# Nine reorderings of VectorE and TensorE work in the later stages of a two-block transformer kernel

**Profile.** The page is one execution under the profiler, slowest core; times in us unless marked ns, Lnnn a source line. Parts: engine busy times, 40 slices in busy tenths (PEclk is TensorE's granted clock), DMA queues, the critical chain, the costliest instruction groups (busy, mean ns, idle before and its releaser), DMA issues.

```text
span 1824.9 us, 21904 instructions
## 1 busy us (share of the span) xinstructions
PE 1800.5 (99%) x8508; PEld 1464.4 (80%) x8510; DVE 879.2 (48%) x1218; ACT 623.1 (34%) x913; POOL 532.5 (29%) x340
## 2 busy tenths in 40 slices
PE   9999999999999999999999999999999999999999
PEld 8877778888888887788888888877677888888877
DVE  5556563333334756553333334479665432333357
ACT  4344522122222335422222223334645332221244
POOL 1222255141325521054142325423122220210233
PEclk9999999999999999999999999999999999999999
DMA  6322222222222234235222322322122222232222
GB/s 205 106 90 76 75 79 95 98 99 92 92 93 99 85 115 130 90 113 126 94 92 92 108 98 85 117 81 70 56 78 97 97 101 92 92 109 87 104 92 93
DMA packets 36609, 177.70 MB, mean 97 GB/s; under 512 B 4504, under 2 KB 11448, under 8 KB 17464
## 3 DMA queue, kind: packets, MB, share of 16 engines
q1 hardware_dynamic: 35360, 175.06, 28.6%
q10 hardware_dynamic: 1176, 1.63, 0.7%
HBM read 161.99 MB, written 3.67 MB: 91 GB/s over the span
## 4 chain that ended last, share of the span: by engine, by line
PE 86%; DVE 9%; ACT 2%; issue 1%; POOL 1%; DMA 1%; SPq 0%; DVEq 0%; ACTq 0%; POOLq 0%
PE ps L548 22%; PE ps L550 22%; PE ps L549 22%; PE ps L592 3%; PE ps L602 3%; PE ps L591 3%; DVE wlo L1690 1%; PE ps L804 1%; PE ps L766 1%; PE ps L815 1%; DVE idx_score L2133 1%; PE ps L972 1%; DVE top L2131 1%; PE ps L982 1%; PE ps L614 1%
## 5 line engine op out<-in xcount | busy, mean ns | idle before, releaser
L1690 DVE TENSOR_TENSOR wlo<-raw,whi 128x2048 fp32r<-128x2048 f32 x135 | 330.2, 2446 | 309.0 <-ACT whi L1204 308.6
L548 PE MATMUL ps<-xb,whi 128*128 128x512 f32 (+1 forms) x996 | 388.3, 390 | 2.4 <-ACT probs L1265 0.9
L550 PE MATMUL ps<-xb,wlo 128*128 128x512 f32 (+1 forms) x996 | 386.3, 388 | 0.0
L549 PE MATMUL ps<-xb,whi 128*128 128x512 f32 (+1 forms) x996 | 386.2, 388 | 0.0
L1204 ACT ACTIVATE whi<-raw 128x2048 fp32r<-128x2048 f32 x144 | 274.9, 1909 | 326.0 <-PE ps L550 249.3
L548 PE MATMUL ps<-xa_hi,whi 128*128 128x512 f32 x788 | 308.9, 392 | 1.7 <-DVE wlo L1690 1.0
L550 PE MATMUL ps<-xa_hi,wlo 128*128 128x512 f32 x788 | 307.0, 390 | 0.0
L549 PE MATMUL ps<-xa_lo,whi 128*128 128x512 f32 x788 | 306.9, 389 | 0.0
L548 PEld LDWEIGHTS ps<-xb,whi 128*128 128x128 f32 x996 | 187.1, 188 | 45.0 <-issue 6.3
L550 PEld LDWEIGHTS ps<-xb,wlo 128*128 128x128 f32 x996 | 187.1, 188 | 38.4
L549 PEld LDWEIGHTS ps<-xb,whi 128*128 128x128 f32 x996 | 187.1, 188 | 37.6
(11 more groups left out here) (328 smaller groups left out, 2419.3 us busy)
## 6 DMA issues: line engine op xcount, KB each, us to landing
raw<-wst SPq DMA_DIRECT2D x149, 1024.0 KB, 4.9
stage<-qk_raw SPq DMA_DIRECT2D x32, 128.0 KB, 2.4
h<-xT SPq DMA_DIRECT2D x4, 512.0 KB, 7.4
mla_qn<-q_nope SPq DMA_DIRECT2D x8, 256.0 KB, 2.7
mla_v<-v_tok SPq DMA_DIRECT2D x8, 256.0 KB, 2.7
outT<-h SPq DMA_DIRECT2D x7, 256.0 KB, 2.0
bias_scratch<-bias_rows ACTq DMA_DIRECT2D x1, 1536.0 KB
raw<-wst SPq DMA_DIRECT2D x2, 512.0 KB, 6.1
```

The source lines that it names most:

```text
L548: pe.matmul(out, lhs_hi, rhs_hi, start=first, stop=False)
L549: pe.matmul(out, lhs_hi, rhs_lo, start=False, stop=False)
L550: return pe.matmul(out, lhs_lo, rhs_hi, start=False, stop=last)
L1690: dve.tensor_tensor(wlo[slot][:, :], raw[slot][:, :], whi[slot][:, :].bitcast(F32), ALU.subtract).then_inc(wlo_done, 1)
```

**Timings so far.**

- time, median of 3 runs: 1826.29 us (1826.1 to 1826.35)
- the profiled execution: its own time, span: 1826.71 us, 1824.9 us
- TensorE (PE) busy: 1800.5 us, 99%
- VectorE (DVE), ScalarE (ACT), GpSimd (POOL) busy: 879.2, 623.1, 532.5 us
- granted TensorE clock: 1.00 of full speed in every stretch
- PE and DVE busy in 700:750 (latent attention): 49.08 and 29.69 of 50 us
- PE and DVE busy in 1200:1250 (index scores, top-k rounds): 48.57 and 46.38 of 50 us
- PE and DVE busy in 1250:1300 and 1300:1350 (attention of the second block): 46.89 and 41.02; 48.11 and 28.75 of 50 us
- PE busy in 1800:1824.9 (last stretch): 20.99 of 24.9 us

**Task.**

```python
def mla_attention(hn, w_dq, q_norm_g, w_uq, w_o, k_nope, k_rope, v, cos, sin):
    cq = rms_norm(hn @ w_dq, q_norm_g)
    q = (cq @ w_uq).reshape(B, S, H, MLA_NOPE + MLA_ROPE)
    ...
        p = jax.nn.softmax(s, axis=-1)
        return jnp.einsum('bhqk,bkhe->bqhe', p.astype(v.dtype), v)
...
def second_block(x, p, rel_bias, ...):
        z = rmsnorm(x, g_mix_pre[i]) @ w_in[i]
        (a_in, a_c, a_b, pv, cq, ck, cv, iq, ik, iw, dq, dk, dv) = jnp.split(z, split_at, axis=-1)
        ya = short_conv_mixer(a_in, a_c, a_b, conv_w[i])
        yb = pool_mixer(pv, pool_w[i], pool_scale[i])
        yc = dsa_mixer(heads(cq), heads(ck), heads(cv), ...)      # top-k keys by an index score
        yd = moba_mixer(heads(dq), heads(dk), heads(dv), ...)
        mix = jnp.concatenate([ya, yb, yc, yd], axis=-1) @ w_out[i]
        x = x + rmsnorm(mix, g_mix_post[i])
        f = swiglu(rmsnorm(x, g_ffn_pre[i]), w_gate_up[i], w_down[i])
        x = x + rmsnorm(f, g_ffn_post[i])
        gate = jax.nn.sigmoid(rmsnorm(x, g_ple[i]) @ w_ple_gate[i])
        x = x + gate * (p[i] @ w_ple_proj[i])
```

**Patch.** Nine places, in the order of the diff. (1) Latent attention on TensorE: in the first head's step the scores of tile 2 of the next head stand ahead of the first head's transposes. (2) The weighted sum of the last head stands after the first two contraction steps of the output projection `wo_b`. (3) In `proj(1)` the four tiles are made one at a time, with `stat` after half of tile 1 and `broadcast` after half of tile 2; they stood before tile 2 and before tile 3. (4) `mean_square(3)` stands ahead of the three `x_lo` of `cq`. (5) The two `ck2` tiles are taken one top-k round earlier. (6) In steps 2, 4 and 6 of the attention of the second block `lo` stands after `mix_lo` and `take_scaled`; it stood before them. (7) The first `lo` of stage `w_out` stands after the fourth of eight scalings of h; it stood after the eighth. (8, 9) The second half of `lo_halves(c + 2)` stands ahead of the wait for `rstd_f` and of the raw tiles' scaling, in the gate/up stage and in the last stage.

```diff
--- before.py
+++ after.py
@@ -984,15 +984,20 @@
                 mm.then_inc(o_done, 1)
 
             def mla_step(par, n, scores=True):
+                ready = lambda j, i: (pn_done, 4 * n + j + 1)
                 if scores:
+                    first = isinstance(n, int) and n == 0
                     mla_scores(1 - par, n + 1, (0, 1))
-                transposes(mla_probs[par], lambda j, i: (pn_done, 4 * n + j + 1), HEADS + n, (0, 1, 2))
-                if scores:
-                    mla_scores(1 - par, n + 1, (2,))
-                transposes(mla_probs[par], lambda j, i: (pn_done, 4 * n + j + 1), HEADS + n, (3,))
-                if scores:
+                    if first:
+                        mla_scores(1 - par, n + 1, (2,))
+                    transposes(mla_probs[par], ready, HEADS + n, (0, 1, 2))
+                    if not first:
+                        mla_scores(1 - par, n + 1, (2,))
+                    transposes(mla_probs[par], ready, HEADS + n, (3,))
                     mla_scores(1 - par, n + 1, (3,))
-                mla_weighted(par, n)
+                    mla_weighted(par, n)
+                else:
+                    transposes(mla_probs[par], ready, HEADS + n)
 
             pe.wait_ge(kr_zero, 1)
             pe.wait_ge(kr_full, 96)
@@ -1003,7 +1008,8 @@
                 mla_step(0, 2 * i + 2)
             mla_step(1, HEADS - 1, scores=False)
 
-            linear("wo_b", 2, xa_hi, xa_lo, (xh_done, xl_done, X["mla_o"]))
+            linear("wo_b", 2, xa_hi, xa_lo, (xh_done, xl_done, X["mla_o"]),
+                   hook=lambda k: mla_weighted(1, HEADS - 1) if k == 2 else None)
             mlp("mlp1", 5, xb_hi, xb_lo, xa_hi, xa_lo, X["mlp1"], 8 * ROUNDS, rows=True)
 
             c, t = C["w_in"], T["w_in"]
@@ -1138,14 +1144,13 @@
 
             def proj(u):
                 c, t = C[f"proj{u}"], T[f"proj{u}"]
-                features(c % 2, c, t, p_hi, p_lo, kt=2, cols=512,
-                         hook=lambda k: stat(8 + 2 * u) if k == 1 and u == 0 else None)
-                for a in range(2):
-                    if a == u:
-                        broadcast(8 + 2 * u)
-                    elif a < u:
-                        stat(8 + 2 * u)
-                    features(c % 2, c, t + 2 + a, p_hi, p_lo, kt=2, cols=512, n=1, a_from=2 + a)
+                norm = 8 + 2 * u
+                at = {(0, 1): stat, (2, 0): broadcast} if u == 0 else {(1, 1): stat, (2, 1): broadcast}
+                for a in range(4):
+                    if u == 0 and a == 1:
+                        continue
+                    features(c % 2, c, t + a, p_hi, p_lo, kt=2, cols=512, n=2 if u == 0 and a == 0 else 1, a_from=a,
+                             hook=lambda k: at[a, k](norm) if (a, k) in at else None)
 
             for k in range(2):
                 pe.wait_ge(xl_done, X["p"] + k + 1)
@@ -1999,11 +2004,11 @@
                 take_scaled(cq_raw[:, a, :], t + 4 + a)
             lo(c + 4, c % 2)
             take_scaled(cq_raw[:, 2, :], t + 6)
+            mean_square(3, 256)
             for a in range(3):
                 x_lo(cq_lo[:, a, :], cq_raw[:, a, :], g("q", a), cq_hi[:, a, :], X["cq"] + a)
 
             c, t = C["ukv"], T["ukv"]
-            mean_square(3, 256)
             lo(c + 1, (c + 1) % 2)
             take_rstd(3)
             for a in range(8):
@@ -2192,9 +2197,10 @@
             n_rounds = ROUNDS_TOP * (QT - 1)
             top_at = [0, 10, 20, 28, 33, 36, 40, 44, n_rounds]
             index_sum(1)
-            top_rounds(top_at[0], top_at[1])
+            top_rounds(top_at[0], top_at[1] - 1)
             for a in range(2):
                 take_scaled(ck2[:, a, :], T_CK + a)
+            top_rounds(top_at[1] - 1, top_at[1])
             index_sum(2)
             top_rounds(top_at[1], top_at[2])
             index_sum(3)
@@ -2229,10 +2235,6 @@
                 elif jb == 6:
                     for j in range(4):
                         pool_mean(j)
-                if jb % 2 == 0 and jb:
-                    if jb == 2:
-                        dve.wait_ge(wlo_done, POOL_LO[1])
-                    lo(c + jb // 2 + 1, (c + jb // 2 + 1) % 2)
                 if jb >= 2 and jb % 2 == 0:
                     mix_lo(MIX_PAIR[(jb - 2) // 2], PAIR_O[(jb - 2) // 2 % 2][:, :], 1.0)
                 if jb < 2:
@@ -2245,6 +2247,10 @@
                         dve.memset(pool_v[:, :, 0:PAD], 0.0).then_inc(pool_zero, 1)
                 elif jb == 6:
                     take_scaled(conv_gate[:, 0, :], T_PROJ[jb])
+                if jb % 2 == 0 and jb:
+                    if jb == 2:
+                        dve.wait_ge(wlo_done, POOL_LO[1])
+                    lo(c + jb // 2 + 1, (c + jb // 2 + 1) % 2)
             for a in range(2):
                 mix_lo(MIX_POOL[a], ps[(T_POOL + a) % 4][:, :], g("pool_scale", a))
                 dve.wait_ge(xl_done, X["mix"] + MIX_POOL[a] + 1)
@@ -2254,14 +2260,14 @@
             mix_lo(MIX_PAIR[3], PAIR_O[1][:, :], 1.0)
             mix_lo(MIX_CONV[1], conv_y[:, 1, :], 1.0)
 
+            c, t = C["w_out"], T["w_out"]
             for k in range(KD):
                 ins = dve.scalar_tensor_tensor(out=h[:, k, :], in0=h[:, k, :], scalar=g("final", k), in1=r1_f[:, :],
                                                op0=ALU.mult, op1=ALU.mult)
+                if k == 3:
+                    lo(c + 1, (c + 1) % 2)
             ins.then_inc(x2_done, 1)
-
-
-            c, t = C["w_out"], T["w_out"]
-            for u in range(4):
+            for u in range(1, 4):
                 lo(c + u + 1, (c + u + 1) % 2)
             for a in range(2):
                 x_lo(p_lo[:, a, :], p_raw[:, a, :], 1.0, p_hi[:, a, :], X["p"] + a)
@@ -2317,12 +2323,12 @@
                             sum_squares(squares2, 9)
                             lo_halves(c + 2, (0,), 2)
                             mean_square(9, D)
+                            lo_halves(c + 2, (1,))
                             dve.wait_ge(rstd_f_done, 9)
                         tt = t + 2 * s
                         if first and isinstance(i, int) and s == 0:
                             scale_raw(gate_t[:, 0, :], 0, tt)
                             scale_raw(up_t[:, 0, :], 1, tt + 1)
-                            lo_halves(c + 2, (1,))
                             continue
                         tile_ready(tt, 4, i)
                         if not (first and isinstance(i, int)):
@@ -2380,9 +2387,7 @@
                     dve.wait_ge(silu_done, N_SILU + k - 1)
                     dve.tensor_tensor(gate_t[:, a, :], ps[tt % 4][:, :], rstd_f[:, :], ALU.mult)\
                         .then_inc(bank_free[tt % 4], 1)
-                if u == 0:
-                    lo_halves(c + 2, (1,))
-                elif u == 1:
+                if u == 1:
                     lo(c + 3, (c + 3) % 2)
                 if u:
                     for a in range(2):
```

**Forecast.** TensorE was taken to bound the kernel, busy 1800.5 of 1824.9 us. Terms 1.7 + 0.7 + 2.1 + 1.0 + 0.6 = 6.1 us, raised to 6.5 for hidden stall, gave 1819.8 us, 8 times in 10 between 1817.8 and 1822.8.

**Effect.** Change in run time: -0.33%.

| | before | after |
|---|---|---|
| time, median of 7 runs | 1826.29 us (1826.0 to 1826.35) | 1820.16 us (1819.86 to 1820.58) |
| ratio after / before, 95% interval | | 0.9967 (0.9957 to 0.9977) |
| profiled execution: its own time, span | 1826.71, 1824.9 us | 1820.26, 1818.5 us |
| granted TensorE clock | 1.00 | 1.00 |

The account below looks back on a forecast made before the run.

Parts of the forecast that it names:

- the attention of the second block: Score matmuls wait 1.1 us for conv_gate and 1.0 us for pool_v; evicting ahead of the low part gives 2.1 us.
- latent attention: Waits for the first head's normalised probabilities (0.9 us) and the last head's transposed ones (0.8 us) are filled: 1.7 us.
- the half low part of gate/up: In the gate/up stage, ends a 0.7 us wait for wlo; counted within a joint 1.0 us with the low part of w_out.
- the risk that masks and minima start 2.3 us later: Low parts behind waiting evictions delay exponentials after three of them: 6.9 us lost, 1829.7 us; slower by over 0.2%: 0.02.
- The 3.5 us: Gain said to remain elsewhere in the kernel if delayed masks and minima lose 6.9 us.
- the low part of w_out: In stage w_out, made 2.6 us earlier, ends a 0.6 us wait; counted jointly with the half low part of gate/up: 1.0 us.
- the earlier eviction of ck: Wait for ck shortens by 0.9 of 1.1 us, but TensorE waits at dk's banks instead, set by VectorE: 0.
- the mean square ahead of the low parts of cq: Put ahead of three low parts, it ends TensorE's wait for rstd_t: 0.7 us.
- the earlier norm sum in the per-tile projection: In proj(1), stat three matmuls earlier takes 0.65 us off the 1.9 us wait for xb; counted as 0.6 us.
- the 0.4 us added for hidden stall: Stalls hide about 0.16 us each, some 1 us over seven waits; half set against new waits, raising 6.1 to 6.5 us.

**Why the prediction was right, and where single terms were off.**

**The main cause.** TensorE bounds the kernel (1801 us busy both times, at the full granted clock), and the change made it wait less; the kernel went from 1826.29 to 1820.16 us. The largest part is the attention of the second block: each second step made a 2.3 us low part of the next weights on VectorE and only then emptied the PSUM bank that TensorE's next scores needed. With the low part put behind that eviction, alone on the kernel before, the time fell by 2.25 us (1823.94 against 1826.19). The two moves in latent attention alone gave 1.89 us (1824.40 against 1826.29). By the start times of the same instructions in both traces, most of the rest came from the low part between the scalings of h (0.78 us), the mean square ahead of three low parts (0.43), the per-tile projection with its earlier norm sum (0.35) and the half low part of gate/up (0.21).

**Right: the attention of the second block, 2.1 us forecast, 2.1 us by the traces and 2.25 by the single run.** The prediction compared when the tile was complete (about 1296.7 us) with when its bank came free (just before 1300.1), and so saw room for the eviction ahead of the low part. It named the risk that masks and minima start 2.3 us later in three places, and there it misread the order: two of the three low parts have masks behind them, and before the change too these masks stood behind the low part and the eviction. The two changed places with each other, so the masks could only come later if the tile came late. They started at 1296.53 instead of 1299.91 us and at 1317.04 instead of 1321.44, which is 0.4 and 0.25 us more than the lead of the stretch ahead of each. The 3.5 us that it set against this risk as gained elsewhere is not the sum of its other terms either, which is 4.0. That VectorE's list lets nothing pass is what the Trainium skill states of ScalarE's, VectorE's and GpSimd's queues (PSUM — Partial Sum Buffer, Engine vs sequencer instructions): they are strict first in, first out. The trace agrees: in the kernel before, a complete tile stood for 2.65 us (1296.66 to 1299.31) while VectorE made the low part of the weights and one of an activation.

**Right: latent attention, 1.7 us forecast, 1.89 measured.** Both waits (0.9 and 0.8 us) ended. By the start times the first move gave 0.88 us, its drawn gap, and the second 1.00, more than its gap. A gap is drawn only from the modelled end of a matmul (390 ns), while the next one could have started 227 ns after its start, so up to 0.16 us of a stall is not seen. The same shows in the low part of w_out: its drawn wait was 0.6 us, the gain 0.78.

**Right in size, wrong in place: the earlier eviction of ck, 0 forecast, 0.1 measured.** The prediction argued from VectorE's busy share (46.4 of 50 us) that TensorE would wait later instead, and placed that at dk's banks. With the eviction of ck alone put back behind its tenth top-k round in the kernel after, the 1.1 us stall returned and the time rose by 0.3 us, 0.1 to 0.15 of it in this stretch. But the waits for dk stay at 0.4 us in every version; 0.86 of the 0.98 us won at ck were given back within 4 us, at the end of the same index scores: there TensorE needs a bank that waits for one of two `idx_relu` buffers that VectorE's index sum frees, and that sum started at 1206.85 instead of 1209.86 us, with the old lead of 3.0 us. With the maxima of four top-k rounds between ck and dk taken twice, the wait for `idx_relu` grew from 0.3 to 2.7 us and that for dk not at all.

**Wrong: the half low part of gate/up, said to end a 0.7 us wait; 0.21 us gained and 0.6 us of the wait left.** The step that failed is the reading of "TensorE waits for wlo, made by VectorE" as "VectorE is late". VectorE had been idle for 5.92 us when it began that low part; it waited for ScalarE's high part, which stood behind GpSimd's row of three operations of 1.3 us each. In the kernel before:

```profile
1428.50 1.46 POOL L2584 TENSOR_TENSOR hid_t<-silu_t,up_t 128x512 f32<-128x512 f32 x1 [4.00 <-ACT silu_t L1636]
...
1435.93 2.29 DVE L1690 TENSOR_TENSOR wlo<-raw,whi 128x2048 fp32r<-128x2048 f32 x1 [5.92 <-ACT whi L1204]
```

With GpSimd's two products made ahead of the first low part, the wait of 0.6 us ended and the kernel took 1819.48 us, 0.7 less. The 0.2 us that the change did give are in one row: GpSimd's first product took 1.46 us before, with VectorE's half low part beside it, and 1.28 us after, without. It was counted together with the low part of w_out as 1.0 us; the low part of w_out gave 0.78 us by the start times, so that the sum of the two, 0.99, came out as forecast by chance.

**Too large: the mean square ahead of the low parts of cq, 0.7 us forecast, 0.43 measured.** The wait for rstd_t ended, and TensorE then waited 0.3 us for the bank of `k_nope`. VectorE takes that bank after another low part, whose ScalarE half starts at 647.90 us before and 647.59 after: that 0.31 us is the start-up's, so this chain did not move with the mean square. The low part itself took 2.50 us instead of 2.29, as a sum on GpSimd was running when it began, and so the bank came free only 0.10 us earlier. By these rows the 0.2 us that it lost are most of what the term lacks; no run takes them away alone.

```profile
648.50 1.37 POOL L2418 TENSOR_TENSOR ssq<-cq_raw 128x512 f32<-128x512 f32 x1
...
649.52 2.50 DVE L1695 TENSOR_TENSOR wlo<-raw,whi 128x2048 fp32r<-128x2048 f32 x1 [0.55 <-ACT whi L1209]
...
653.40 0.51 PE L548 MATMUL ps<-ckv_hi,whi 128*128 128x512 f32 x1 [0.27 <-DVE k_nope L1974]
```

**Too large: the earlier norm sum in the per-tile projection, 0.6 us forecast, 0.35 measured.** The prediction moved the sum by three matmuls, 0.65 us, and took its operand for ready. In the kernel after, the chain of waits runs into the sum from VectorE's last addition of squares (start 1760.37 us, 0.70 long; the sum starts at 1761.12): the data came last, not the place in TensorE's list. The last matmul ahead of the sum starts at 1760.65, so that the sum, 0.23 us behind it, would have started at 1760.88: 0.24 us were lost there. The wait for `xb` behind it fell by 0.7 us (1.5 to 0.8), twice what reached the end.

**The sum.** 6.5 us forecast, 6.1 measured, 1819.8 us against 1820.16. By the start times the parts gave 5.9 us: the two terms that were too large (0.5 us together) stand against 0.3 us more than forecast in latent attention and at ck, and the 0.4 us added for hidden stall did not come on top. The other 0.3 us of the traces is the shorter wait for the DMA of `mla_qr`, which no part of the change set out to shorten. That the forecast lay within 0.4 us is thus partly luck.

**What to carry to other kernels.**

Before a move, ask three questions of the wait's releaser: was the releasing engine busy or idle just before (an idle one waits for somebody else; at gate/up, moving its work gave 0.2 us of 0.7), when was its operand complete, and which other instruction of its list the freed time will run into. Put an eviction that hands back a bank ahead of long preparatory work if its tile is complete by then, and look for the idle stretch behind it that the long work can fill. To see what a part is worth, compare the starts of the same instruction in both traces: a stall that ends (1.1 us at ck) can be given back within 4 us, with no new wait of that length in the list.

**What the hardware showed that was not expected.**

With the maxima of four top-k rounds taken twice on VectorE (2.3 us more work), a single wait of TensorE grew from 0.3 to 2.7 us, and the kernel took 5.85 us more. Only 2.4 us of it are the wait. The granted clock fell from 1.00 to 0.5 just after it (0.54, 0.50, 0.50 and 0.75 in four stretches of 2 us from 1228 on) and was back at 1.00 by 1236, and matmuls of 512 columns started 0.43 us apart instead of 0.23, by which another 3.1 us were lost. Ahead of it TensorE was busy for 1.30 of 4 us. The Trainium skill (TensorE: Matmul & The Clock Gate, Part 1: The HAM clock gate) says that the gate has two levels, 1.2 and 2.4 GHz, and that the engine's recent activity sets which; this trace agrees, with 0.50 as the lower one. In the kernels before and after, whose waits inside are at most 1.5 us long, the clock stayed at 1.00.

GpSimd and VectorE slow each other in these rows. GpSimd's product `conv_in` took 1.27 us before and 3.25 us after, when VectorE's 2.28 us low part started beside it:

```profile
1294.49 3.25 POOL L2549 TENSOR_TENSOR conv_in<-conv_in,conv_gate 128x512 f32<-128x512 f32 x1 [16.78 <-DVE conv_gate L1974]
```

It is off the path here: no wait of TensorE above 0.2 us is left in that stretch. The other way round, VectorE's 2.3 us low part near 649 us took 2.50 us instead of 2.29 when it began 0.35 us before a sum on GpSimd ended. The Trainium skill (SBUF — State Buffer, Summary: rules for kernel authors) says that with two SBUF inputs on VectorE while GpSimd reads SBUF, the second to issue is blocked until the first is done. The rows fit that nearly: 1.98 us longer with 2.12 us of the low part still to run, and 0.21 us longer with 0.35 us of the sum still to run.
